# Three adaLN accumulations moved from the sparse and local attention pairs into the output stage of a two-layer trunk

## The chip, the cores and the metric

The kernel runs on one core of a Trainium2 chip. The metric is the device time of one execution in microseconds (us). A measurement of this kernel is the median of several executions on the same chip.

## What is computed

The reference is a two-layer trunk, batch 1, 256 tokens, width 2048, all in f32. Cut to what matters here:

```python
cond = silu(c)
for i in range(2):
    mod = cond @ ada_w[i] + ada_b[i]                    # 2048 x 12288 weights per layer
    sh1, sc1, g1, sh2, sc2, g2 = split(mod, 6)
    h = rmsnorm(x, norm_mix[i]) * (1 + sc1) + sh1
    y = nsa_mla_mixer(h, ...) if i % 2 == 0 else fox_mixer(h, ...)
    x = x + g1 * y
    h = rmsnorm(x, norm_ffn[i]) * (1 + sc2) + sh2
    x = x + g2 * swiglu(h, ...)
```

The mixer of layer 0 has eight heads of sparse attention (compressed, selected and window branch), eight latent-attention heads (MLA), and one output projection, `concatenate([o_nsa, o_mla]) @ w_out`, 2048 by 2048. The vector `sc2` of layer 0 is first needed after that projection, at the FFN's norm.

## The kernel before

**Weights.** Every weight comes in units of 1 MB (128 partitions by 2048 f32). SyncE issues one DMA per unit, in a fixed order, into a ring `RAW` of four slots (`RING = 4`; `load`, DMA lines 549 and 556). SyncE issues in order, and before it issues a unit it waits until the unit four places earlier in its order has been used up: a weight unit when VectorE has made its low part, an adaLN unit when VectorE has accumulated it. A weight unit is split for f32 accuracy: ScalarE copies its high part into `WHI` (line 685, `hi`), VectorE subtracts to get the low part `WLO` (line 1910, `lo`), and TensorE forms three products (high by high, low by high, high by low; lines 1161 to 1163, in the output stage 1654 to 1656). `WHI` and `WLO` have two buffers; `hi` of a unit waits until TensorE has used the unit two places earlier.

**adaLN.** The six vectors `cond @ ada_w` per layer are not formed on TensorE as ordinary products. A unit of kind "a" is one tile of 128 rows of the weights of one vector; VectorE multiplies it by the 128 values of `cond` and adds it to a 128 by 2048 accumulator `ACC` (`ada`, line 1920 for a vector's first tile, 1923 for the others). After 16 tiles TensorE sums `ACC` over the partitions with 16 f32 matmuls against ones (`finish`, line 1207), and VectorE adds bias and gain (`modulate`, lines 1946 and 1948). The tiles come in one order for the whole program, `ADA_ORDER`: 16 tiles of layer 0's first gate, 16 of its second scale, called `(0, SC2)`, then 16 of its second shift, and so on. All but one of the vectors share one accumulator, so a vector's first tile waits for the sum of the vector before. Which stage takes how many tiles is written by hand.

**Order around the change.** Nothing is scheduled by a planner: each engine's order is the order of its statements.

- *Pair stage.* Eight pairs of heads (four of the selected, four of the window branch). Per pair TensorE forms scores, the turned probabilities and the values (lines 1478, 1489, 1507 to 1510) and one unit of the compression weights (line 1458, a "row" unit, read straight from the ring); VectorE runs `logits(p)` (lines 2229 to 2234), one `ada`, and `outputs(p - 1)` (lines 2241 to 2254). Loads alternate: one row unit, one adaLN unit.
- *Latent stage.* Eight units of MLA weights, interleaved with adaLN units and with the compressed attention. It ends with `mla_unit(6)`, the sum of `(0, SC2)`, `mla_turn(5)` (line 1552), `mla_unit(7)`.
- *Output stage.* The first two of four column chunks of `w_out` are taken together: units `c0[0]`, `c1[0]`, `c0[1]`, ..., `c1[3]`, each in two halves (`out_unit(i, j, half)`, 12 products per half), and between the halves stand the four MLA pairs 8 to 11: `scores`, `turn_p`, `values` on TensorE, exponentials on ScalarE, `logits` and `outputs` (line 2259) on VectorE. `eo_turn(e)` (line 1640) transposes two heads of the attention output before their halves need them; `eo_turn(6)` needs `outputs(10)`, `eo_turn(7)` needs `outputs(11)`. Behind each weight unit come as many adaLN tiles as this table says:

```python
for n, count in enumerate((0, 1, 1, 1, 2, 1, 1, 2)):
    src, nk, cols, kt0 = rows(wout, 512 * (n % 2), 512)[n // 2]
    early[n % 2].append(plan.unit("w", src=src, nk=nk, cols=cols, kt0=kt0))
    self.out_ada.append([plan.unit("a") for _ in range(count)])
```

- *Rest of the projection.* `x_turn` (line 1257) transposes a finished part of the new `x` (VectorE lines 2400 and 2402 add the chunk), then chunks 2 and 3, whose first unit is called `c2[0]` here, run through lines 1161 to 1163.

Of the kernel before, what the change touches and what calls it, by code (L numbers as in the profile page):

```python
# [23 lines left out]
KT = D // P  # L24
EPS, NEG = 1e-6, -1e30
RING = 4
SH1, SC1, G1, SH2, SC2, G2 = range(6)
GATES = ((0, G1), (0, G2), (1, G1), (1, G2))
GATE_OF = {"out0": 0, "down00": 1, "down01": 1, "down02": 1, "out1": 2, "down10": 3, "down11": 3, "down12": 3}
N_CMP, CMP_LEN, CMP_STRIDE = 15, 32, 16  # L30
NSA_SCALE, MLA_SCALE, FOX_SCALE = 128 ** -0.5, 192 ** -0.5, 128 ** -0.5
# [163 lines left out]
class Machine:  # L195
# [157 lines left out]
    def make_plan(self, t):  # L353
# [20 lines left out]
        for g in range(4):  # L374
# [11 lines left out]

        self.even_in.append(plan.chunk("even_in", 7, [
            (tuple(win[:, a:b].rearrange("(k p) n -> p k n", p=P) for a, b in ((2560, 2584), (3608, 3672))), KT, 88, 0)], buf=0))
        self.cmp_in, self.nsa_ada = [[], []], []
        for i, n in enumerate(("nsa_cmp_w1_k", "nsa_cmp_w1_v")):  # L390
            for src, nk, cols, kt0 in rows(t[n][0], 0, 256, per=8, tiles=32):
                self.cmp_in[i].append(plan.unit("r", src=src, nk=nk, cols=cols, kt0=kt0))
                self.nsa_ada.append(plan.unit("a"))
        self.mla_in = ([plan.chunk("mla", i, rows(t["mla_w_uq"][0], 384 * i, 384, tiles=4), 1, buf=(i + 1) % 2) for i in range(4)]
                       + [plan.chunk("mla", 4 + i, rows(t["mla_w_ukv"][0], 512 * i, 512, tiles=4), (2, 2, 1, 1)[i], buf=(i + 1) % 2) for i in range(4)])
        early, self.out_ada, self.out_order = [[], []], [], []
        for n, count in enumerate((0, 1, 1, 1, 2, 1, 1, 2)):
            src, nk, cols, kt0 = rows(wout, 512 * (n % 2), 512)[n // 2]
            early[n % 2].append(plan.unit("w", src=src, nk=nk, cols=cols, kt0=kt0))
            self.out_ada.append([plan.unit("a") for _ in range(count)])  # L400
            self.out_order += [early[n % 2][-1]] + self.out_ada[-1]
# [89 lines left out]
            return ("st_copied", key)  # L491
        return ("y_read", key)

    def sum_bank(self, v):

        return 5 if v == (0, SC2) else 2 if v == (1, SC2) else 6

    def staged_by(self, key):

# [26 lines left out]
def sync_program(block, nc, t, out, m):  # L526

    @block.sync
    def _(sp):
# [76 lines left out]
                load(u)  # L606
        load_chunks(m.even_in[3:])
        cmp_units = m.cmp_in[0] + m.cmp_in[1]
        for n, (u, a) in enumerate(zip(cmp_units, m.nsa_ada)):
            load(u)  # L610
            load(a)
            if n == 1:
                wait("ss_ready", ("even_in", 6))
                for i, name in enumerate(("nsa_cmp_w2_k", "nsa_cmp_w2_v")):
                    m["w2c_full"].tick(sp.dma_start(m.W2C[:, i], t[name][0].rearrange("(k p) n -> p k n", p=P)), "all", 16)
# [527 lines left out]
def tensor_program(block, nc, t, out, m):  # L1143

    @block.tensor
    def _(pe):
        mm, turn = nc.tensor.matmul, nc.tensor.transpose

        def wait(name, key):
            pe.wait_ge(m[name].sem, m[name].at(key))  # L1150
# [47 lines left out]
        def finish(v, blocks=range(KT)):  # L1198

            if v in GATES:  # L1200
                vector_rows(v)
                return
            pe.wait_ge(m["ada_used"].sem, ADA_DONE[v])
            acc = m.adder(v)
            bank = m.sum_bank(v)
            for j in blocks:
                ins = mm(m.PS[:, bank, j:j + P], acc[:, P * j:P * j + P], m.ONE, start=True, stop=True)
            m["ada_sum"].tick(ins, (v, 3))

        def vector_rows(v):  # L1210
# [408 lines left out]
        cmp_values(1)  # L1619
        mla_unit(6)  # L1620
        wait("cmp_o", 1)
        finish((0, SC2))
        mla_turn(5)
        rope_turn(0)
        mla_unit(7)
# [3 lines left out]
        def eo_turn(e):  # L1629

            if e == 0:
                wait("heads_kept", ("mla", 6))
            elif e == 2:
                wait("qk_kept", ("mla", 7))
            else:
                wait("lo_split", ("eo", e - 1))
            wait(*(("o_ready", 4 + e) if e >= 4 else ("cmp_o", e // 2)))
            for j in range(2):
                for tb in range(2):
                    ins = turn(m.eo_half(e)[:, j, P * tb:P * tb + P], m.O[:, 2 * e + j, P * tb:P * tb + P], m.ID)  # L1640
            m["t_done"].tick(ins, ("eo", e))

        def out_unit(i, j, half):
            c, u = m.even_out[i], m.even_out[i].w[j]
            if j == half == 0:
                wait(*m.freed_by(c.before))
            wait("lo_split", ("eo", 2 * j + half))
            pe.wait_ge(m["lo_ready"].sem, u.n + 1)
            whi, wlo = (w[:, u.n % 2, :].rearrange("p (k n) -> p k n", n=512) for w in (m.WHI, m.WLO))
            for k in (2 * half, 2 * half + 1):  # L1650
                for tb in range(2):
                    xh, xl = (a[:, u.kt0 + k, P * tb:P * tb + P] for a in (m.GHI, m.GLO))
                    dst = m.acc(c.buf)[:, tb, :]
                    mm(dst, xh, whi[:, k, :], start=j == k == 0, stop=False)
                    mm(dst, xh, wlo[:, k, :], start=False, stop=False)
                    ins = mm(dst, xl, whi[:, k, :], start=False, stop=j == k == 3)
            if half:
                ins.then_inc(m["w_used"].sem, 1)

        eo_turn(0)  # L1660
        wait("sum_read", (0, SC2))
        wait("qk_kept", ("rope", 0))
        scores(8)
        mla_turn(6)
        rope_turn(2)
        eo_turn(1)
        mla_turn(7)
        out_unit(0, 0, 0)
        turn_p(8)
        eo_turn(2)  # L1670
        out_unit(0, 0, 1)
# [212 lines left out]
def vector_program(block, nc, t, out, m):  # L1884

    @block.vector
    def _(dve):
# [3 lines left out]
        def wait(name, key):  # L1891
            dve.wait_ge(m[name].sem, m[name].at(key))
# [32 lines left out]
        def finish(v):  # L1925

            layer, seg = v
            n = 2 * layer + (seg >= SH2)
            if v in GATES:
                wait("grow_bias", GATES.index(v))  # L1930
                wait("ada_sum", (v, 3))
                m["gate_summed"].tick(TT(m.GSUM, m.PS[:, 6, :], m.GSUM, ALU.add), GATES.index(v))
                return
            wait(*(("columns_done", v) if v in m.in_rows.values() else ("ada_sum", (v, 3))))
            modulate(layer, seg, n, m.PS[:, m.sum_bank(v), 0:KT])

        def modulate(layer, seg, n, total):
            bias = m.VC[:, V_ADA + 96 * layer + KT * seg:V_ADA + 96 * layer + KT * seg + KT]
# [330 lines left out]
        for p in range(8):  # L2269
            if p:  # L2270
                logits(p)
            ada(m.nsa_ada[p])
            if p:
                outputs(p - 1)

# [77 lines left out]
        for u in mla_ada[5]:  # L2353
            ada(u)
        lo(mla[7])
        finish((0, SC2))
        for u in mla_ada[6] + mla_ada[7]:
            ada(u)
        lo(c0[0])
        eo_low(0)  # L2360
        logits(8)
        eo_low(1)
        lo(c1[0])
        eo_low(2)
        ada(m.out_ada[1][0])
        outputs(8)
        logits(9)
        lo(c0[1])
        eo_low(3)
        ada(m.out_ada[2][0])  # L2370
        lo(c1[1])
        ada(m.out_ada[3][0])
        outputs(9)
        logits(10)
        eo_low(4)
        lo(c0[2])
        ada(m.out_ada[4][0])
        eo_low(5)
        lo(c1[2])
        ada(m.out_ada[4][1])  # L2380
        outputs(10)
        logits(11)
        lo(c0[3])
        eo_low(6)
        ada(m.out_ada[5][0])
        lo(c1[3])
        outputs(11)
        eo_low(7)
        for u in m.out_ada[6] + m.out_ada[7]:
            ada(u)  # L2390

        def residual(c):

# [352 lines left out]
```

## Time and profile before

| | before |
|---|---|
| median of 3 runs | 2523.28 us (2522.18 to 2525.64) |
| the profiled execution | 2522.75 us |
| its span in the profile | 2520.9 us |
| mean granted TensorE clock | 0.984 |
| busy share: TensorE, VectorE, ScalarE | 96 %, 67 %, 41 % |
| pair stage | about 272 to 318 us of the span |
| latent stage | about 318 to 388 us |
| output stage up to the last half unit | about 388 to 464 us |

Times in the trace are microseconds from the start of the span. A bracket behind a row is the idle time of that engine just before it and what ended it. A busy share is an average over stages with different limits: what a change in one stage is worth is read from the waits of that stage. TensorE's matmuls overlap one another, so the step from one start to the next is shorter than the duration of one.

### The profile page before, as it was taken

The numbers are of one execution on the slowest core, as the hardware profiler recorded it, in microseconds if no ns is written. First come the engines' busy times: TensorE is split into PE (matmuls) and PEld (weight loads), VectorE is DVE, ScalarE is ACT, GpSimd is POOL, SyncE is SP. The second block draws the span as 40 slices with busy tenths as digits, with TensorE's granted clock in tenths as the row PEclk, the third lists the DMA queues.
The fourth block names the chain that finished last, engine by engine and source line by source line (L and its number), as shares of the span: only waits on it lengthen the run. The fifth ranks groups of instructions, "written<-read, shape, count | busy, mean of one in ns | idle before, by whom it ended". The sixth has DMA issues, their size and how long they took to land.

```text
span 2520.9 us, 29144 instructions
## 1 busy us (share of the span) xinstructions
PE 2432.3 (96%) x11664; PEld 1987.8 (79%) x11664; DVE 1701.0 (67%) x1350; ACT 1030.0 (41%) x979; POOL 14.3 (1%) x29
## 2 busy tenths in 40 slices
PE   5899799999999999999999999999999999999998
PEld 3678687778878887888877888888788888888886
DVE  6879977886776667666766666777867554445446
ACT  2234434453333333333544444545434333333334
POOL 0000000000000000000000000000000000000000
PEclk8899989999999999999999999999999999999999
DMA  9979966867886878778788897998678656556553
GB/s 352 350 274 353 328 231 230 315 234 271 290 326 234 301 264 307 260 267 311 231 173 224 195 223 195 270 312 308 235 254 311 238 184 193 189 184 200 183 189 129
DMA packets 266837, 637.68 MB, mean 253 GB/s; under 512 B 16352, under 2 KB 27360, under 8 KB 245360
## 3 DMA queue, kind: packets, MB, share of 16 engines
q1 hardware_dynamic: 264800, 627.35, 75.4%
q0 software_dynamic: 1360, 6.33, 0.7%
q10 hardware_dynamic: 576, 2.59, 0.3%
q8 instruction: 71, 1.16, 0.2%
q14 instruction: 30, 0.25, 0.0%
HBM read 634.10 MB, written 2.13 MB: 252 GB/s over the span
## 4 chain that ended last, share of the span: by engine, by line
PE 84%; DVE 7%; DMA 4%; issue 3%; ACT 2%; SPq 0%; DVEq 0%; ACTq 0%
PE PS L1161 25%; PE PS L1163 25%; PE PS L1162 25%; DVE WLO L1910 2%; ACT WHI L685 1%; DVE ACC L1923 1%; DMA RAW<-in_fox_w_in 1%; DMA PRO<-in_ada_w 1%; DVE ACC L2029 1%; PE PS L1239 1%; PE PS L1747 1%; DMA RAW<-in_ada_w 1%; PE PS L1330 1%; PE PS L1331 1%; PE PS L1332 1%
## 5 line engine op out<-in xcount | busy, mean ns | idle before, releaser
L1161 PE MATMUL PS<-WHI,AHI 128*128 128x512 f32 x2024 | 796.4, 393 | 8.4 <-DVE WLO L1910 6.7
L1163 PE MATMUL PS<-WHI,ALO 128*128 128x512 f32 x2024 | 789.3, 390 | 0.0
L1162 PE MATMUL PS<-WLO,AHI 128*128 128x512 f32 x2024 | 788.7, 390 | 0.0
L1910 DVE TENSOR_TENSOR WLO<-RAW,WHI 128x2048 fp32r<-128x2048 f32 (+2 forms) x217 | 492.1, 2268 | 327.2 <-ACT WHI L685 327.1
L685 ACT ACTIVATE WHI<-RAW 128x2048 fp32r<-128x2048 f32 (+2 forms) x217 | 411.9, 1898 | 687.2 <-PE PS L1163 493.1
L2510 DVE TENSOR_TENSOR WLO<-RAW,WHI 128x2048 fp32r<-128x2048 f32 x174 | 398.8, 2292 | 350.8 <-ACT WHI L1002 350.8
L1002 ACT ACTIVATE WHI<-RAW 128x2048 fp32r<-128x2048 f32 x174 | 333.7, 1918 | 577.3 <-PE PS L1163 559.4
L1161 PEld LDWEIGHTS PS<-WHI,AHI 128*128 128x128 f32 x2024 | 380.8, 188 | 91.4 <-DVE WLO L1910 6.6
L1163 PEld LDWEIGHTS PS<-WHI,ALO 128*128 128x128 f32 x2024 | 380.5, 188 | 79.9
L1162 PEld LDWEIGHTS PS<-WLO,AHI 128*128 128x128 f32 x2024 | 380.9, 188 | 76.8
L1161 PE MATMUL PS<-WHI,GHI 128*128 128x512 f32 x864 | 340.5, 394 | 3.9 <-DVE WLO L1910 3.0
L1163 PE MATMUL PS<-WHI,GLO 128*128 128x512 f32 x864 | 337.1, 390 | 0.0
L1162 PE MATMUL PS<-WLO,GHI 128*128 128x512 f32 x864 | 337.0, 390 | 0.0
L1923 DVE SCALAR_TENSOR_TENSOR ACC<-RAW,COND,ACC 128x2048 f32<-128x2048 f32 x94 | 220.4, 2345 | 0.7
L1161 PEld LDWEIGHTS PS<-WHI,GHI 128*128 128x128 f32 x864 | 162.6, 188 | 45.3 <-issue 9.9
L1163 PEld LDWEIGHTS PS<-WHI,GLO 128*128 128x128 f32 x864 | 162.6, 188 | 34.4
L1162 PEld LDWEIGHTS PS<-WLO,GHI 128*128 128x128 f32 x864 | 162.6, 188 | 32.5
L2521 DVE SCALAR_TENSOR_TENSOR ACC<-RAW,COND,ACC 128x2048 f32<-128x2048 f32 x60 | 140.7, 2346 | 0.1
L867 ACT ACTIVATE L<-L,NM 128x128 f32<-128x128 f32 x80 | 35.4, 446 | 59.8 <-DVE NM L2234 59.8
L2029 DVE SCALAR_TENSOR_TENSOR ACC<-PRO,COND,ACC 128x512 f32<-128x512 f32 x60 | 45.0, 750 | 7.4 <-DMA PRO<-in_ada_w 5.7
L1330 PE MATMUL PS<-WHI,AHI 128*128 128x512 f32 x96 | 41.8, 436 | 6.9 <-DVE ALO L2014 6.7
L2400 DVE TENSOR_TENSOR TF<-PS,GROW 128x1024 f32<-128x1024 f32 x28 | 34.2, 1220 | 13.9 <-PE PS L1163 13.9
(339 smaller groups left out, 1724.1 us busy)
## 6 DMA issues: line engine op xcount, KB each, us to landing
RAW<-in_ffn_w SPq DMA_DIRECT2D x264, 1024.0 KB, 5.2
RAW<-in_ada_w SPq DMA_DIRECT2D x176, 1024.0 KB, 5.8
RAW<-in_fox_w_in SPq DMA_DIRECT2D x64, 1024.0 KB, 8.4
RAW<-in_even_w_in SPq DMA_DIRECT2D x28, 1024.0 KB, 7.2
PRO<-in_ada_w SPq DMA_DIRECT2D x16, 1024.0 KB, 12.5
RAW<-in_even_w_out SPq DMA_DIRECT2D x16, 1024.0 KB, 6.8
RAW<-in_fox_w_out SPq DMA_DIRECT2D x16, 1024.0 KB, 6.7
RAW<-in_nsa_cmp_w_k SPq DMA_DIRECT2D x4, 1024.0 KB, 6.8
```

Source lines behind the costliest of these rows:

```text
L685: A(m.w_view(m.WHI, u), m.w_view(m.RAW, u), ACT.Copy).then_inc(m["hi_ready"].sem, 1)
L867: m["exp_done"].tick(A(m.L[:, b, h, cols], m.L[:, b, h, cols], ACT.Exp, bias=m.NM[:, b, j:j + 1], accum_out=m.SM[:, b, j:j + 1]), p)
L1002: A(m.WHI[:, (up.w0 + j) % 2, :], m.RAW[:, (up.s0 + s) % RING, :], ACT.Copy).then_inc(m["hi_ready"].sem, 1)
L1161: mm(dst(tb), xh, whi[:, k, :], start=first and k == 0, stop=False)
L1162: mm(dst(tb), xh, wlo[:, k, :], start=False, stop=False)
L1163: ins = mm(dst(tb), xl, whi[:, k, :], start=False, stop=last and k == nk - 1)
L1330: mm(dst, xh, whi[:, k, :], start=kt == 0, stop=False)
L1910: TT(m.w_view(m.WLO, u), m.w_view(m.RAW, u), m.w_view(m.WHI, u).bitcast(F32), ALU.subtract).then_inc(m["lo_ready"].sem, 1)
L1923: STT(out=acc[:], in0=raw, scalar=m.COND[:, kt:kt + 1], in1=acc[:], op0=ALU.mult, op1=ALU.add).then_inc(m["ada_used"].sem, 1)
L2029: ins = STT(out=acc, in0=src, scalar=by, in1=acc, op0=ALU.mult, op1=ALU.add)
L2510: TT(m.WLO[:, (up.w0 + j) % 2, :], m.RAW[:, (up.s0 + s) % RING, :], m.WHI[:, (up.w0 + j) % 2, :].bitcast(F32), ALU.subtract).then_inc(m["l ...
L2521: STT(out=m.ACC[:], in0=m.RAW[:, slot, :], scalar=m.COND[:, col], in1=m.ACC[:], op0=ALU.mult, op1=ALU.add).then_inc(m["ada_used"].sem, 1)
```

## The change

The second scale `(0, SC2)` still takes 16 tiles. Before, eight of them were accumulated in the pair stage and eight in the latent stage. Now the pairs 1, 4 and 7 have no tile (`PAIRS_WITH_ADA`), five stay in the pairs, ten are in the latent stage (whose counts are the same, so two tiles that belonged to the second shift are the second scale's now), and the sixteenth is the first tile of the output stage. The output stage takes 12 tiles instead of 9, by the counts (1, 1, 2, 2, 2, 2, 1, 1). The second scale's sum on TensorE moves from the latent stage into the first half unit of the output stage, after six of its twelve products, and VectorE's `finish` behind `eo_low(1)`. The sum is written to other columns of a PSUM bank, 112 columns wide instead of 128. `values(11)` moves from behind `out_unit(1, 2, 1)` into its middle, and VectorE's order in the output stage is written anew around the 12 tiles.

```diff
+PAIRS_WITH_ADA = (0, 2, 3, 5, 6)
...
-                self.nsa_ada.append(plan.unit("a"))
+                pair = len(self.cmp_in[0]) + len(self.cmp_in[1]) - 1
+                if pair in PAIRS_WITH_ADA:
+                    self.nsa_ada[pair] = plan.unit("a")
...
-        for n, count in enumerate((0, 1, 1, 1, 2, 1, 1, 2)):
+        for n, count in enumerate((1, 1, 2, 2, 2, 2, 1, 1)):
...
-    def sum_bank(self, v):
-
-        return 5 if v == (0, SC2) else 2 if v == (1, SC2) else 6
+    def sum_room(self, v):
+
+        return self.PS[:, 5, 384:512] if v == (0, SC2) else self.PS[:, 2 if v == (1, SC2) else 6, 0:256]
...
-        for n, (u, a) in enumerate(zip(cmp_units, m.nsa_ada)):
+        for n, u in enumerate(cmp_units):
             load(u)
-            load(a)
+            if n in m.nsa_ada:
+                load(m.nsa_ada[n])
...
-            bank = m.sum_bank(v)
+            room = m.sum_room(v)
+            n = min(P, room.shape[1] - KT)
             for j in blocks:
-                ins = mm(m.PS[:, bank, j:j + P], acc[:, P * j:P * j + P], m.ONE, start=True, stop=True)
+                ins = mm(room[:, j:j + n], acc[:, P * j:P * j + P], m.ONE[:, 0:n], start=True, stop=True)
...
         mla_unit(6)
         wait("cmp_o", 1)
-        finish((0, SC2))
         mla_turn(5)
         rope_turn(0)
         mla_unit(7)
...
-        def out_unit(i, j, half):
+        def out_unit(i, j, half, within=lambda: None):
...
                     mm(dst, xh, whi[:, k, :], start=j == k == 0, stop=False)
                     mm(dst, xh, wlo[:, k, :], start=False, stop=False)
                     ins = mm(dst, xl, whi[:, k, :], start=False, stop=j == k == 3)
+                if k % 2 == 0:
+                    within()
             if half:
                 ins.then_inc(m["w_used"].sem, 1)
 
+        def mix_scale():
+            wait("l_ready", 8)
+            finish((0, SC2))
+
         eo_turn(0)
-        wait("sum_read", (0, SC2))
         wait("qk_kept", ("rope", 0))
...
-        out_unit(0, 0, 0)
+        out_unit(0, 0, 0, mix_scale)
+        wait("sum_read", (0, SC2))
         turn_p(8)
         eo_turn(2)
         out_unit(0, 0, 1)
...
         out_unit(1, 2, 0)
         turn_p(11)
-        out_unit(1, 2, 1)
-        values(11)
+        out_unit(1, 2, 1, lambda: values(11))
         out_unit(0, 3, 0)
         eo_turn(7)
         out_unit(1, 3, 0)
...
                 logits(p)
-            ada(m.nsa_ada[p])
+            if p in m.nsa_ada:
+                ada(m.nsa_ada[p])
             if p:
                 outputs(p - 1)
...
         lo(mla[7])
-        finish((0, SC2))
         for u in mla_ada[6] + mla_ada[7]:
             ada(u)
+        out_ada = m.out_ada
         lo(c0[0])
         eo_low(0)
+        ada(out_ada[0][0])
         logits(8)
         eo_low(1)
+        finish((0, SC2))
         lo(c1[0])
         eo_low(2)
-        ada(m.out_ada[1][0])
+        ada(out_ada[1][0])
         outputs(8)
         logits(9)
         lo(c0[1])
         eo_low(3)
-        ada(m.out_ada[2][0])
+        ada(out_ada[2][0])
         lo(c1[1])
-        ada(m.out_ada[3][0])
+        ada(out_ada[2][1])
         outputs(9)
         logits(10)
+        ada(out_ada[3][0])
         eo_low(4)
         lo(c0[2])
-        ada(m.out_ada[4][0])
+        ada(out_ada[3][1])
         eo_low(5)
+        ada(out_ada[4][0])
         lo(c1[2])
-        ada(m.out_ada[4][1])
+        ada(out_ada[4][1])
         outputs(10)
         logits(11)
+        ada(out_ada[5][0])
         lo(c0[3])
         eo_low(6)
-        ada(m.out_ada[5][0])
+        outputs(11)
+        ada(out_ada[5][1])
         lo(c1[3])
-        outputs(11)
+        ada(out_ada[6][0])
         eo_low(7)
-        for u in m.out_ada[6] + m.out_ada[7]:
-            ada(u)
+        ada(out_ada[7][0])
 
```

TensorE, end of the latent stage, before: the last products of `mla_unit(6)`, then the sum of the accumulator (line 1207, stationary `ACC`), `mla_turn(5)` (line 1552) and the rotary turns (line 1564).

```order
L1161 MATMUL PS<-WHI,CQH 128x512
L1162 MATMUL PS<-WLO,CQH 128x512
L1163 MATMUL PS<-WHI,CQL 128x512
L1207 MATMUL PS<-CON,ACC 128x128 x16
L1552 MATMUL PS<-CON,ST 128x128 x4
L1564 MATMUL PS<-CON,KRO 128x128 x2
L1564 MATMUL PS<-CON,S 128x128 x2
```

TensorE now, from the last turn of the latent heads (line 1557) into the first half unit of the output stage (lines 1658 to 1660):

```order
L1557 MATMUL PS<-CON,ST 128x128 x4
L1658 MATMUL PS<-WHI,GHI 128x512
L1659 MATMUL PS<-WLO,GHI 128x512
L1660 MATMUL PS<-WHI,GLO 128x512
L1658 MATMUL PS<-WHI,GHI 128x512
L1659 MATMUL PS<-WLO,GHI 128x512
L1660 MATMUL PS<-WHI,GLO 128x512
L1212 MATMUL PS<-CON,ACC 128x112 x16
L1658 MATMUL PS<-WHI,GHI 128x512
L1659 MATMUL PS<-WLO,GHI 128x512
L1660 MATMUL PS<-WHI,GLO 128x512
```

The sum (now line 1212) is gone from the latent stage, where `mla_turn(5)` follows `mla_unit(6)` at once, and stands among the products of the first output half unit.

VectorE, second half of the output stage, before: `eo_low(4)` (2014), `lo` of `c0[2]` (1910), a tile (1923), `eo_low(5)`, `lo` of `c1[2]`, a tile, then `outputs(10)` (2241, 2259) and the start of `logits(11)` (2219).

```order
L2014 TENSOR_TENSOR GLO<-PS,GHI 128x512
L1910 TENSOR_TENSOR WLO<-RAW,WHI 128x2048
L1923 SCALAR_TENSOR_TENSOR ACC<-RAW,COND,ACC 128x2048
L2014 TENSOR_TENSOR GLO<-PS,GHI 128x512
L1910 TENSOR_TENSOR WLO<-RAW,WHI 128x2048
L1923 SCALAR_TENSOR_TENSOR ACC<-RAW,COND,ACC 128x2048
L2241 RECIPROCAL RC<-SM 128x4
L2259 TENSOR_TENSOR O<-PS,RC 128x512
L2219 TENSOR_SCALAR L<-PS 128x2x128
```

The same place now, with `lo` at line 1919, tiles at 1932, `eo_low` at 2023 and `outputs(10)` at 2250 and 2268:

```order
L1932 SCALAR_TENSOR_TENSOR ACC<-RAW,COND,ACC 128x2048
L2023 TENSOR_TENSOR GLO<-PS,GHI 128x512
L1919 TENSOR_TENSOR WLO<-RAW,WHI 128x2048
L1932 SCALAR_TENSOR_TENSOR ACC<-RAW,COND,ACC 128x2048
L2023 TENSOR_TENSOR GLO<-PS,GHI 128x512
L1932 SCALAR_TENSOR_TENSOR ACC<-RAW,COND,ACC 128x2048
L1919 TENSOR_TENSOR WLO<-RAW,WHI 128x2048
L1932 SCALAR_TENSOR_TENSOR ACC<-RAW,COND,ACC 128x2048
L2250 RECIPROCAL RC<-SM 128x4
L2268 TENSOR_TENSOR O<-PS,RC 128x512
L2228 TENSOR_SCALAR L<-PS 128x2x128
```

Two more tiles stand here: one ahead of `eo_low(4)`, and one between `eo_low(5)` and `lo` of `c1[2]`. The tile behind `lo` of `c0[2]` is now the one that stands four places ahead of `c1[2]` in the order of the loads (`out_ada[3][1]`, `c0[2]`, two tiles, `c1[2]`); before, that place was held by the tile ahead of `outputs(9)` (`out_ada[3][0]`).

## Rows read from the trace of the kernel before

**Rows 1.** Profile page, engines and the chain that ended last.

```profile
PE 2432.3 (96%) x11664; PEld 1987.8 (79%) x11664; DVE 1701.0 (67%) x1350; ACT 1030.0 (41%) x979; POOL 14.3 (1%) x29
...
PE 84%; DVE 7%; DMA 4%; issue 3%; ACT 2%; SPq 0%; DVEq 0%; ACTq 0%
```

**Rows 2.** Timeline (start us, duration us, engine, line, operation), VectorE, fifth pair.

```profile
294.07 2.35 DVE L1923 SCALAR_TENSOR_TENSOR ACC<-RAW,COND,ACC 128x2048 f32<-128x2048 f32 x1
296.34 0.17 DVE L2241 RECIPROCAL RC<-SM 128x4 f32<-128x4 f32 x1
```

**Rows 3.** Timeline, TensorE and VectorE, second pair.

```profile
278.75 0.39 PE L1510 MATMUL PS<-NV,PT 128*128 128x128 f32 x2
...
279.25 1.13 DVE L2252 TENSOR_SCALAR O<-PS,RC 128x128 f32<-128x128 f32 x4
```

**Rows 4.** Timeline, TensorE, after the last pair.

```profile
315.66 0.51 PE L1507 MATMUL PS<-NV,PT 128*128 128x128 f32 x2 [1.19 <-ACT PT L877]
```

**Rows 5.** Timeline, SyncE, TensorE and ScalarE, end of the latent stage.

```profile
372.95 0.38 SPq L556 DMA_DIRECT2D RAW<-in_mla_w_ukv  x1
...
375.53 3.81 PE L1207 MATMUL PS<-CON,ACC 128*128 128x128 f32 x32 [0.45 <-DVE ACC L1923]
381.09 0.66 PE L1552 MATMUL PS<-CON,ST 128*128 128x128 f32 x4 [1.76 <-ACT ST L893]
...
378.16 1.91 ACT L685 ACTIVATE WHI<-RAW 128x2048 fp32r<-128x2048 f32 x1 [15.26 <-DMA RAW<-in_mla_w_ukv]
```

**Rows 6.** Timeline, VectorE, start of the output stage.

```profile
393.16 0.42 DVE L2219 TENSOR_SCALAR L<-PS 128x256 f32<-128x256 f32 x1 [2.61 <-PE PS L1480]
```

**Rows 7.** Timeline, SyncE and ScalarE, loads of the output stage.

```profile
421.67 0.38 SPq L556 DMA_DIRECT2D RAW<-in_even_w_out  x1
459.76 0.38 SPq L556 DMA_DIRECT2D RAW<-in_even_w_out  x1
...
464.78 1.91 ACT L685 ACTIVATE WHI<-RAW 128x2048 fp32r<-128x2048 f32 x1 [8.03 <-DMA RAW<-in_even_w_out]
```

**Rows 8.** Timeline, VectorE, third and fourth quarter of the output stage.

```profile
429.06 2.29 DVE L1910 TENSOR_TENSOR WLO<-RAW,WHI 128x2048 fp32r<-128x2048 f32 x1 [1.11 <-ACT WHI L685]
431.27 2.34 DVE L1923 SCALAR_TENSOR_TENSOR ACC<-RAW,COND,ACC 128x2048 f32<-128x2048 f32 x1
...
439.88 0.69 DVE L2259 TENSOR_TENSOR O<-PS,RC 128x512 f32<-128x512 f32 x1
```

**Rows 9.** Timeline, TensorE, last third of the output stage.

```profile
443.41 0.60 PE L1640 MATMUL PS<-CON,O 128*128 128x128 f32 x4
...
446.62 0.82 PE L1489 MATMUL PS<-CON,L 128*128 128x128 f32 x6
...
455.49 0.63 PE L1640 MATMUL PS<-CON,O 128*128 128x128 f32 x4 [1.23 <-DVE O L2259]
...
467.09 1.09 PE L1257 MATMUL PS<-CON,X 128*128 128x128 f32 x8 [2.78 <-DVE X L2402]
...
469.38 0.57 PE L1161 MATMUL PS<-WHI,GHI 128*128 128x512 f32 x1 [1.20 <-DVE WLO L1910]
```

**Rows 10.** Timeline, ScalarE, the copies behind the last exponentials.

```profile
444.78 1.90 ACT L685 ACTIVATE WHI<-RAW 128x2048 fp32r<-128x2048 f32 x1
446.59 0.57 ACT L696 ACTIVATE GHI<-PS 128x512 fp32r<-128x512 f32 x1
447.48 0.82 ACT L877 ACTIVATE PT<-PS 128x768 f32<-128x768 f32 x1 [0.32 <-PE PS L1489]
```

**Rows 11.** Timeline, VectorE, first residual of the output stage.

```profile
464.56 1.22 DVE L2400 TENSOR_TENSOR TF<-PS,GROW 128x1024 f32<-128x1024 f32 x1
```

**Rows 12.** Windows: us, PE, PEld, DVE, ACT, POOL busy, granted clock, DMA, GB/s.

```profile
375.00:380.00 5.00, 3.88 (x33) 3.65 (x32) 0.38 (x1) 1.84 (x2) 0.00 (x0) 1.00 1.03 405
...
470.00:475.00 5.00, 5.00 (x17) 3.98 (x17) 4.97 (x4) 3.10 (x5) 0.00 (x0) 0.70 0.94 354
```

**Rows 13.** Profile page, DMA issues, the output weights.

```profile
RAW<-in_even_w_out SPq DMA_DIRECT2D x16, 1024.0 KB, 6.8
```

More of the change, by code:

```diff
@@ L388, in make_plan @@
             (tuple(win[:, a:b].rearrange("(k p) n -> p k n", p=P) for a, b in ((2560, 2584), (3608, 3672))), KT, 88, 0)], buf=0))
-        self.cmp_in, self.nsa_ada = [[], []], []
+        self.cmp_in, self.nsa_ada = [[], []], {}
         for i, n in enumerate(("nsa_cmp_w1_k", "nsa_cmp_w1_v")):
@@ L1934, in finish @@
             wait(*(("columns_done", v) if v in m.in_rows.values() else ("ada_sum", (v, 3))))
-            modulate(layer, seg, n, m.PS[:, m.sum_bank(v), 0:KT])
+            modulate(layer, seg, n, m.PS[:, 6, 0:KT] if v in m.in_rows.values() else m.sum_room(v)[:, 0:KT])
         def modulate(layer, seg, n, total):
```

## The prediction

> **What bounds the kernel now.** I read the page first: TensorE is busy 96 % of the span, and 84 % of the chain that ended last is its work [rows 1]. So the reader should ask of each edit only whether TensorE gets more work, or waits longer or shorter. In the stages that the change touches I then read the timeline engine by engine, looking at what ends each wait: VectorE in the pair stage [rows 2, 3], ScalarE and a load at the end of the latent stage [rows 4, 5], nothing in most of the output stage, where TensorE itself is the bound, and three waits near its end, 1.23, 2.78 and 1.20 us, all for VectorE [rows 9]. About 0.2 % (5.0 us) is what a measurement can tell from no change here: 2518.2 to 2528.3 us.
>
> **Pairs: -2.3 us.** One tile holds VectorE for 2.27 us, start to next start [rows 2]. In the fifth pair (number 4) nothing but the tile stands between the logits and the outputs, which run without idle time, so its removal shortens the pair by the whole 2.27. In the second pair (number 1) the outputs start at 279.25, right as TensorE ends the values that they read (278.75 + 0.39) [rows 3]; without the tile VectorE would wait for them: 0. After the last pair (number 7) TensorE waits for ScalarE's copy of the turned probabilities, which does not pass through the tile [rows 4]: 0. Bounds: 0, if TensorE's own work of a pair takes over, and 3 x 2.27 = 6.8. I take one tile, since a row names the cover of the other two. SyncE issues three DMAs fewer there and three more later; an issue is 0.4 us on a queue that waits for slots most of the time [rows 5, 7]: nothing.
>
> **The sum: +3.5 us.** On TensorE it takes 3.81 us in the latent stage, and behind it TensorE is still idle for 1.76 us, because ScalarE copies the last latent weight only at 378.16, after a load issued at 372.95 [rows 5]. The load waits for a slot, not for the sum. So taking the sum away there saves nothing; `mla_turn(5)` starts as late as before, and TensorE is now idle for some 6.1 us in a row (0.45 + 3.81 + 1.76). In the output half unit it stands among products that never wait, so there it costs its length: 3.81 x 112/128 = 3.3 if it goes by columns, 3.8 if it doesn't; I take 3.5. Its accumulator is complete in time: the sixteenth tile (2.27) fits in VectorE's 2.61 us of idle time before `logits(8)` [rows 6].
>
> **Two or three waits in place of one: +5.8 us.** A new tile hides in the output stage as long as VectorE is not waited for, which holds for the first half. The place where it ends is `c1[2]`. Before, its load went out at 421.67, when an early tile freed the slot [rows 7]. Now the slot is freed by the tile behind `lo` of `c0[2]`. I work on the old clock, leaving out a shift common to all engines: `lo` at 429.06, that tile from 431.27 to 433.5 [rows 8], load out at 433.6, in place 5.0 us later, as the load of 459.76 was for the copy at 464.78 [rows 7], so 438.6; copy 1.9, `lo` 2.2, a tile 2.3, and `outputs(10)` 0.9 [rows 2, 7, 8] end at 445.9, some 446.1 with the hand-offs between engines. `eo_turn(6)` needs them and stood at 443.41 [rows 9]: a wait of 2.7. Then `logits(11)` and the exponentials: before, `outputs(10)` ended at 440.57 and the exponentials 4.2 later, at 444.78 [rows 8, 10]; now at 450.3, while `turn_p(11)`, 3.2 behind `eo_turn(6)` [rows 9], would come at 449.3: 1.0. `values(11)` used to have a whole half unit ahead of it, now half of one (6 products at some 0.23 = 1.4). ScalarE meanwhile copies a weight, a half of `GHI` and the turned tile, 1.8 + 0.6 + 0.8 [rows 10], against 0.7 of turns and 1.4 of products: 1.0. Behind that the copy of `c1[3]` waits for its buffer until `out_unit(1, 2, 1)` ends, then 1.9 and 2.2 for `lo`, against 2.75 + 0.5 of products and turns: 0.9, and 0.2 for hand-offs. Sum 5.8. Bounds: 0, if the load comes as early as before, and 5.8 + 1.8 = 7.6, by the median landing of these loads, 6.8 us [rows 13]; I take 5.0, because that row is the same kind of load, of the same stage and out of the same queue. The Trainium skill (DMA: Bandwidth & Descriptors, Anatomy of one DMA) fits a transfer as about 2.0 us plus its bytes over 436 GB/s, an estimate of 4.4 us for 1 MB. By that the first wait and the sum would be 0.6 lower; the measured 5.0 decides.
>
> **Tail: -4.1 us.** Three tiles stood behind `eo_low(7)` and held up the residual, which started at 464.56 [rows 11]. Now one is left there, and `outputs(11)` comes ahead of `lo` of `c1[3]`. So the 1.23 before `eo_turn(7)` and the 2.78 before `x_turn` go [rows 9]. Late next is `lo` of `c2[0]`: its buffer comes free one half unit (2.75) before the end, then residual 2 x 1.2 and `lo` 2.3 on VectorE [rows 8, 11] end 2.0 us after the last product, against 1.1 of turns [rows 9]: 1.0 to 1.2 of wait, as the 1.20 now. Say -4.1. If VectorE were late by another tile, 2.3 of it would stay.
>
> **The clock: 0.** After the waits of 2.78 and 1.20 TensorE ran at 1.2 GHz: the granted clock of 470 to 475 is 0.70, which is 3 us at half speed there, with a little before it, and so some 1.6 us lost [rows 9, 12]. With only some 1.1 of idle time left there I take that back: -1.6. But the latent stage, granted 1.00 from 375 to 380 because the sum runs then [rows 12], now has 6.1 us of idle time, twice the 2.78 that was enough: another such stretch over `mla_unit(7)`, +1.6; bounds 0 and 3.3 (two stretches). The Trainium skill (TensorE: Matmul & The Clock Gate, HAM oscillation) speaks against this part of the change: it warns that a burst of matmuls behind a wait starts throttled, and prices it at half of the throttled time. The trace agrees: some 1.6 lost in some 3.3 us [rows 12].
>
> **Sum.** -2.3 + 3.5 + 5.8 - 4.1 - 1.6 + 1.6 = +2.9 against the profiled execution's 2522.75, which is 0.5 below the median: **2525.7 us**. Nothing behind the output stage changes.
>
> **Rivals.** *Slower: the load of `c1[2]` lands late.* If it takes the median 6.8 instead of 5.0, TensorE waits 4.5 instead of 2.7 before `eo_turn(6)`, long enough for a fall of the clock like the one after 2.78: + 1.8 + 1.6, so 2529.1 us. It decides from about 6 us of landing time. For it: the median, and that the output stage now carries more loads; against it: rows 7. With two slow stretches in the latent stage it would be 2530.8. *The pairs pay in full.* If all three tiles count, 4.5 more goes: 2521.2. For it: the outputs and logits of neighbouring pairs run on VectorE without idle time. Against it: the values [rows 3] and ScalarE [rows 4] are there already. *The new waits do not come*, since the tiles run earlier than I place them: without the 5.8, 2519.9. Against it: `lo` of `c0[2]` had to wait for ScalarE before [rows 8], and the tile stands behind it. With the pairs in full as well it is 2515.4, and faster.
>
> **Chances.** Forecast 0.58; late load 0.24; pairs in full 0.08; no new waits 0.05; both of these 0.05. The forecast's own terms spread over 2524 to 2529 (the second clock stretch, the bound of the sum), with some 0.08 of it above 2528.3. Slower: 0.24 + 0.08 = 0.32. Faster: the last case and a little of the one before, 0.07. Same: 0.61. The range goes from 2520.3, between the two cheaper cases, to 2531.0, the late load with both clock terms.
>
> **What would show it.** Right: outputs and logits of pairs 4 and 5 about 2.3 us closer; no matmul for 6 us ahead of `mla_turn(5)`, and half-speed products after it; the sum at 3.3 to 3.8 us with no wait before it; the load of `c1[2]` issued right after a tile and TensorE waiting 2 to 3 us for VectorE before `eo_turn(6)`, then about 1 before `turn_p(11)`, `values(11)` and `c1[3]`; no wait before `eo_turn(7)` and `x_turn`. Wrong: a load of `c1[2]` that goes out ahead of that tile, a sum that waits, or TensorE at full clock through the latent stage.

## The result and the profile after

| | before | changed |
|---|---|---|
| median | 2521.79 us (12 runs, 2516.3 to 2525.87) | 2526.80 us (12 runs, 2523.03 to 2531.43) |
| ratio, 95 % interval | 1 | 1.0021 (1.0012 to 1.0029) |
| span of the profiled execution | 2520.9 us | 2527.1 us |

The changed kernel is 0.2 % slower, some 5.3 us (3.0 to 7.3), at the bound of what can be told from no change. The forecast was 2525.7 us, +2.9. The time is forecast better than the change: the execution that the forecast starts from, 2522.75, lies 1.0 above the median of the 12, and +2.9 is just under the interval of the measured change.

VectorE in the pair stage of the changed kernel (timeline; start, duration, engine, line, operation), to be held against [rows 2] and [rows 3]:

```profile
279.59 1.13 DVE L2261 TENSOR_SCALAR O<-PS,RC 128x128 f32<-128x128 f32 x4 [3.15 <-PE PS L1515]
...
290.85 0.17 DVE L2250 RECIPROCAL RC<-SM 128x4 f32<-128x4 f32 x1
294.40 0.17 DVE L2250 RECIPROCAL RC<-SM 128x4 f32<-128x4 f32 x1
...
316.71 1.12 DVE L2263 SCALAR_TENSOR_TENSOR O<-PS,RC,O 128x128 f32<-128x128 f32 x4 [1.61 <-PE PS L1515]
```

and the last outputs of the kernel before:

```profile
318.40 1.13 DVE L2254 SCALAR_TENSOR_TENSOR O<-PS,RC,O 128x128 f32<-128x128 f32 x4 [1.10 <-PE PS L1510]
```

Without its tile the second pair only waits: the outputs start at 279.59 (279.25 before), after 3.15 us of waiting for TensorE. The fifth pair is 290.85 to 294.40, 3.55 us; a pair with a tile takes 5.8. After the last pair VectorE waits for TensorE again, 1.61 us instead of 1.10. One of three tiles pays.

TensorE from the end of the latent stage into the output stage, changed kernel:

```profile
376.61 1.09 PE L1557 MATMUL PS<-CON,ST 128*128 128x128 f32 x4 [4.16 <-ACT ST L897]
...
392.83 0.50 PE L1658 MATMUL PS<-WHI,GHI 128*128 128x512 f32 x1
...
394.33 3.72 PE L1212 MATMUL PS<-CON,ACC 128*128 128x112 f32 x32
397.82 0.48 PE L1658 MATMUL PS<-WHI,GHI 128*128 128x512 f32 x1
```

and the first product of the output stage before, for the distance to 381.09 [rows 5]:

```profile
395.38 0.50 PE L1654 MATMUL PS<-WHI,GHI 128*128 128x512 f32 x1
```

The sum takes 3.49 us to the start of the next product, from 394.33 to 397.82, with no wait ahead of it. Where it stood TensorE is idle for 4.16 us. From `mla_turn(5)` to the first output product it is 16.22 us (392.83 - 376.61) instead of 14.29 (395.38 - 381.09). The windows of the changed kernel (us; PE, PEld, DVE, ACT, POOL busy; granted clock; DMA share; GB/s) say why:

```profile
360.00:370.00 10.00, 8.96 (x43) 7.31 (x41) 9.79 (x9) 0.84 (x2) 0.00 (x0) 0.83 0.07 4
370.00:380.00 10.00, 5.84 (x23) 4.78 (x22) 5.34 (x3) 4.17 (x5) 0.00 (x0) 0.76 0.80 310
380.00:390.00 10.00, 10.00 (x44) 7.38 (x43) 7.36 (x5) 4.13 (x7) 0.00 (x0) 0.90 0.90 340
440.00:450.00 10.00, 7.42 (x27) 5.42 (x28) 8.23 (x11) 2.32 (x4) 0.00 (x0) 0.85 0.67 246
```

The granted clock is 0.76 from 370 to 380 and 0.90 from 380 to 390, where it was 1.00 [rows 12]. It had also fallen before, over `mla_unit(6)` (0.83 from 360 to 370), and it falls once more after 440.

The load of `c1[2]`, ScalarE's copy of it, and VectorE around them (timeline of the changed kernel):

```profile
434.68 0.38 SPq L559 DMA_DIRECT2D RAW<-in_even_w_out  x1
...
439.73 1.91 ACT L689 ACTIVATE WHI<-RAW 128x2048 fp32r<-128x2048 f32 x1 [5.32 <-DMA RAW<-in_even_w_out]
...
432.31 2.34 DVE L1932 SCALAR_TENSOR_TENSOR ACC<-RAW,COND,ACC 128x2048 f32<-128x2048 f32 x1
...
441.67 2.29 DVE L1919 TENSOR_TENSOR WLO<-RAW,WHI 128x2048 fp32r<-128x2048 f32 x1 [4.16 <-ACT WHI L689]
...
446.35 0.69 DVE L2268 TENSOR_TENSOR O<-PS,RC 128x512 f32<-128x512 f32 x1
```

The load goes out at 434.68, as the tile that starts at 432.31 ends, and the copy that waits for it starts 5.05 us later. Before, the load went out at 421.67 [rows 7]. TensorE behind it, to be held against [rows 9]:

```profile
447.18 1.09 PE L1644 MATMUL PS<-CON,O 128*128 128x128 f32 x4 [2.58 <-DVE O L2268]
451.89 0.82 PE L1494 MATMUL PS<-CON,L 128*128 128x128 f32 x6
454.46 0.49 PE L1512 MATMUL PS<-MV,PT 128*128 128x128 f32 x2 [0.37 <-ACT PT L881]
...
460.03 0.60 PE L1644 MATMUL PS<-CON,O 128*128 128x128 f32 x4
461.94 0.47 PE L1658 MATMUL PS<-WHI,GHI 128*128 128x512 f32 x1 [1.31 <-DVE WLO L1919]
...
470.30 1.10 PE L1262 MATMUL PS<-CON,X 128*128 128x128 f32 x8
472.59 0.47 PE L1165 MATMUL PS<-WHI,GHI 128*128 128x512 f32 x1 [1.20 <-DVE WLO L1919]
...
498.75 0.47 PE L1165 MATMUL PS<-WHI,GHI 128*128 128x512 f32 x1 [1.71 <-DVE WLO L1919]
```

A wait of 2.58 us stands before `eo_turn(6)`, and its transposes run at half speed (1.09 us, 0.60 before). The waits of 1.23 and 2.78 are gone. The last row, the first product of the fourth chunk, has a wait that the kernel before does not have:

```profile
494.88 0.47 PE L1161 MATMUL PS<-WHI,GHI 128*128 128x512 f32 x1
```

### The profile page after: what moved, and what is told of

It reads as the page before. It is cut to its first block, busy times and chain, and to the rows that moved or that the text cites. A ratio compares the mean times of both kernels' runs of the same rounds, so it can differ in the third digit from the quotient of the medians.

```text
span 2527.1 us, 29143 instructions
## 1 busy us (share of the span) xinstructions
PE 2432.1 (96%) x11664; PEld 1986.0 (79%) x11664; DVE 1701.1 (67%) x1350; ACT 1029.8 (41%) x979; POOL 13.6 (1%) x29
## 4 chain that ended last, share of the span: by engine, by line
PE 79%; DVE 9%; DMA 6%; issue 3%; ACT 3%; SPq 0%; DVEq 0%; ACTq 0%
PE PS L1165 24%; PE PS L1167 23%; PE PS L1166 23%; DVE WLO L1919 2%; ACT WHI L689 2%; DMA RAW<-in_fox_w_in 2%; DVE ACC L1932 1%; DMA RAW<-in_even_w_out 1%; DMA PRO<-in_ada_w 1%; DVE ACC L2038 1%; DMA RAW<-in_even_w_in 1%; PE PS L1756 1%; DMA RAW<-in_ada_w 1%; PE PS L1244 1%; PE PS L1335 1%
## 5 line engine op out<-in xcount | busy, mean ns | idle before, releaser
L1919 DVE TENSOR_TENSOR WLO<-RAW,WHI 128x2048 fp32r<-128x2048 f32 (+2 forms) x217 | 492.1, 2268 | 330.1 <-ACT WHI L689 328.0
```

What stands on the lines that cost most here:

```text
L1919: TT(m.w_view(m.WLO, u), m.w_view(m.RAW, u), m.w_view(m.WHI, u).bitcast(F32), ALU.subtract).then_inc(m["lo_ready"].sem, 1)
```

## Experiments

All ratios are to the kernel before, run on the same chip as the kernel in question; the changed kernel is 1.0021.

### e1: the slot of the late load freed earlier

```diff
-for n, count in enumerate((1, 1, 2, 2, 2, 2, 1, 1)):
+for n, count in enumerate((1, 2, 2, 1, 2, 2, 1, 1)):
         outputs(8)
+        ada(out_ada[1][1])
...
-        ada(out_ada[3][1])
+        ada(out_ada[4][0])
         eo_low(5)
-        ada(out_ada[4][0])
```

> The changed kernel with one adaLN tile of the output stage moved earlier (counts 1, 2, 2, 1, 2, 2, 1, 1), so that the slot of c1[2] is freed by the tile ahead of eo_low(4) and not by the one behind lo of c0[2]. My theory (the load of c1[2] goes out too late because its slot is freed late): the load goes out about 6 us earlier, the wait of 2.58 us before eo_turn(6) and the half-speed stretch behind it (1.5 us) are gone, and the time falls by 3 to 5 us against the changed kernel, so a ratio to the kernel before of 0.9998 to 1.0010. Rival (the transfers of that stage are late because more of them are under way, whatever the order): the wait before eo_turn(6) stays above 1.5 us and the ratio stays near 1.002.

Measured: 1.0001 (0.9992 to 1.0011). SyncE and TensorE of e1:

```profile
430.45 0.38 SPq L559 DMA_DIRECT2D RAW<-in_even_w_out  x1
...
446.69 0.60 PE L1644 MATMUL PS<-CON,O 128*128 128x128 f32 x4
449.90 0.82 PE L1494 MATMUL PS<-CON,L 128*128 128x128 f32 x6
...
459.32 0.47 PE L1658 MATMUL PS<-WHI,GHI 128*128 128x512 f32 x1 [1.30 <-DVE WLO L1919]
```

The load goes out 16.2 us before `eo_turn(6)` starts (446.69 - 430.45); in the changed kernel it was 9.9 before TensorE got there (447.18 - 2.58 - 434.68). No wait is left there, and the 3.2 us to `turn_p(11)` are back. By the ratios, whose intervals do not overlap, this one place is worth some 5 us, about the whole loss of the change; the traces agree with 4.8 (from the first output product to the third chunk 74.92 us in e1, 79.76 in the changed kernel). The slot's order was the cause, not the traffic. The wait before `c1[3]` stays, 1.30 after 1.31: it does not come from the late load.

### e2: other pairs without a tile

```diff
-PAIRS_WITH_ADA = (0, 2, 3, 5, 6)
+PAIRS_WITH_ADA = (0, 1, 3, 5, 7)
```

> The changed kernel with the tiles of pairs 2, 4 and 6 left out of the pair stage instead of those of pairs 1, 4 and 7. My theory (a tile in an inner pair costs VectorE's whole 2.27 us, a tile in pair 1 or 7 nothing, because TensorE or ScalarE is waited for there): the last outputs of the pair stage come 4 to 4.6 us earlier than in the changed kernel, and the time falls by about that, to a ratio to the kernel before of about 1.0003. Rival (every tile taken out of the pairs is worth about 0.75 us, a third of what the stage gained, or TensorE and the loads bound the stage by now): the pair stage ends within 1 us of the changed kernel's, ratio near 1.002.

Measured: 1.0007 (0.9996 to 1.0018). VectorE in e2, the reciprocals of three pairs in a row:

```profile
286.95 0.17 DVE L2250 RECIPROCAL RC<-SM 128x4 f32<-128x4 f32 x1
290.50 0.17 DVE L2250 RECIPROCAL RC<-SM 128x4 f32<-128x4 f32 x1
...
296.34 0.17 DVE L2250 RECIPROCAL RC<-SM 128x4 f32<-128x4 f32 x1
```

Pairs without a tile take 3.55 us, pairs with one 5.84, and the last outputs start at 309.60, 43.7 us behind the first pair's logits, against 48.5 in the changed kernel. That is 4.8 us sooner, a little more than expected. By the ratios 3.5 us arrive, less than expected, and the intervals of e2 and the changed kernel overlap. That VectorE gains by tiles of inner pairs is shown by the rows; how much of it reaches the whole time is not told apart from noise.

### e3 and e4: the sum cut to one matmul, in the place before and in the new one

```diff
             for j in blocks:
+            for j in (range(1) if v == (0, SC2) else blocks):
```

(The first line goes.) In e3 this stands in the kernel before, in e4 in the changed one.

> The kernel before with only one of the 16 matmuls of the second scale's sum in the latent stage (the other 15 blocks of that sum are left out). My theory: the sum is hidden behind the wait for the last latent weight, so nothing is saved; TensorE is idle for about 5.9 us instead, and its clock falls to 1.2 GHz over mla_unit(7), so the first product of the output stage comes 1 to 2 us later after mla_turn(5) than before (14.3 us from one to the other before), and the time is 0 to 2 us above the kernel before. Rival (the sum stood on the path): 3.5 us less. Second rival (the clock does not mind this idle stretch): no change at all, granted clock 1.0 from 375 to 390.

> The changed kernel with only one of the 16 matmuls of the second scale's sum inside the first output half unit (the other 15 blocks are left out). My theory: TensorE never waits there, so the sum costs its length, and leaving 15 of 16 out brings eo_turn(6)'s predecessors 3.3 us forward; the wait before eo_turn(6) follows, because VectorE's chain is paced by the same products. The time falls by about 3.3 us against the changed kernel, ratio to the kernel before about 1.0008. Rival (the sum is absorbed by the waits before eo_turn(6)): that wait grows by 2 to 3.3 us and the time stays near 1.002.

Measured: e3 1.0010 (1.0000 to 1.0020), e4 1.0011 (1.0000 to 1.0021). TensorE of e3:

```profile
376.87 1.12 PE L1552 MATMUL PS<-CON,ST 128*128 128x128 f32 x4 [4.17 <-ACT ST L893]
...
393.00 0.49 PE L1654 MATMUL PS<-WHI,GHI 128*128 128x512 f32 x1
```

Without the sum in its old place the kernel is not faster, if anything slower: 16.13 us from turn to first product instead of 14.29. In the new place, leaving it out saves about 2.5 us by the ratios (1.0021 to 1.0011), the intervals of which overlap; TensorE of e4:

```profile
443.30 1.09 PE L1644 MATMUL PS<-CON,O 128*128 128x128 f32 x4 [3.02 <-DVE O L2268]
```

From the first output product (391.87 in e4) to `eo_turn(6)` it is 51.43 us instead of 54.35, so 2.9 of the 3.3 arrive, and 0.4 goes into a longer wait. So the sum was free where it stood and costs nearly its length where it went.

### e5: work put into the idle stretch

```diff
         wait("cmp_o", 1)
+        for j in range(16):
+            mm(m.PS[:, 5, j:j + P], m.ID, m.ONE, start=True, stop=True)
         mla_turn(5)
```

> The changed kernel with 16 matmuls of constants (identity by ones, into columns that nobody reads) in the place in the latent stage that the sum has left. My theory (the idle stretch there costs clock, and work that fills it is free): the granted clock stays at 1.00 from 370 to 390, the first product of the output stage comes 14.3 us after mla_turn(5) as in the kernel before, not 16.2, and the time falls by 1 to 2 us against the changed kernel: ratio to the kernel before 1.0013 to 1.0017. Rival (the filler delays mla_turn(5), or the clock falls all the same): 16 us from turn to product, ratio 1.002 or more.

Measured: 1.0023 (1.0013 to 1.0032), no gain. The window of e5:

```profile
370.00:380.00 10.00, 7.57 (x44) 6.45 (x43) 5.94 (x3) 5.80 (x7) 0.00 (x0) 0.83 0.75 272
```

The clock fell there all the same, and from turn to first product it was 15.66 us. My theory that filling the stretch pays fell here. In e7, below, the same filler went with a clock of 1.00 and 14.30 us; in e9 it did not (15.17), and even e8, which has the sum itself in that place, took 15.71. With work in the stretch the distance from turn to first product was 14.3 us in three of six traces (the kernel before, e6, e7) and 15.2 to 15.7 in the other three; in all six traces without it (the changed kernel, e1 to e4, e10; e3 has one matmul of 16 there) it was 15.0 to 16.2. Whether the clock falls over `mla_unit(7)` behind such work differs from one profiled execution to the next.

### e6 and e8: the helpful part alone

The kernel before, with the sum and all eight pair tiles in place; only the output stage is changed. The diff is e6's; in e8 the tile (6, 0) stands behind `lo(c1[3])` instead of ahead of it.

```diff
-for n, count in enumerate((0, 1, 1, 1, 2, 1, 1, 2)):
+for n, count in enumerate((0, 2, 1, 1, 2, 1, 1, 1)):
...
         logits(11)
+        ada(m.out_ada[5][0])
         lo(c0[3])
         eo_low(6)
-        ada(m.out_ada[5][0])
-        lo(c1[3])
         outputs(11)
+        ada(m.out_ada[6][0])
+        lo(c1[3])
         eo_low(7)
-        for u in m.out_ada[6] + m.out_ada[7]:
-            ada(u)
+        ada(m.out_ada[7][0])
```

(The tiles ahead of it move up by one, as in e1.)

> The kernel before, with the sum where it was and all eight tiles in the pairs, but the nine tiles of the output stage spread as (0, 2, 1, 1, 2, 1, 1, 1) and outputs(11) ahead of lo of c1[3]: the part of the change that helps, alone. My theory: the waits of 1.23 us before eo_turn(7) and 2.78 us before x_turn go, no new wait comes before eo_turn(6), and the half-speed stretch behind x_turn goes with them: 4 to 5.7 us less than the kernel before, ratio 0.9978 to 0.9985. Rival (the first unit of the third chunk is late anyway, because its load or its low part is): at most 1.5 us less, ratio above 0.9994.

Measured: 0.9996 (0.9987 to 1.0005). VectorE, then TensorE, of e6:

```profile
451.17 2.34 DVE L1923 SCALAR_TENSOR_TENSOR ACC<-RAW,COND,ACC 128x2048 f32<-128x2048 f32 x1
453.43 2.28 DVE L1910 TENSOR_TENSOR WLO<-RAW,WHI 128x2048 fp32r<-128x2048 f32 x1
...
455.86 0.47 PE L1654 MATMUL PS<-WHI,GHI 128*128 128x512 f32 x1 [2.23 <-DVE WLO L1910]
```

A miss, by my own order: the tile at 451.17 stands ahead of a `lo` whose input was ready (ScalarE's copy ran from 449.21 to 451.13), and TensorE waits 2.23 us. So e8:

> The kernel before with the tiles of the output stage spread and outputs(11) moved as in e6, but with the tile (6, 0) behind lo of c1[3] instead of ahead of it. My theory (in e6 that tile stood between outputs(11) and lo of c1[3], whose high part was ready 2.3 us earlier, and cost 2.23 us of wait and a half-speed stretch): lo of c1[3] follows outputs(11) at once, no wait of over 0.5 us remains before eo_turn(7), the first products of c1[3] and x_turn; from the first output product to the first product of the third chunk 71.5 to 72 us (74.0 before, 73.7 in e6), and a ratio to the kernel before of 0.9978 to 0.9990. Rival (the loads of the third and fourth chunk take it back): the stretch shrinks but waits of 1 to 2 us appear behind it, ratio 0.9993 or more.

Measured: 0.9984 (0.9975 to 0.9993). TensorE of e8:

```profile
453.63 0.60 PE L1640 MATMUL PS<-CON,O 128*128 128x128 f32 x4
...
462.59 1.09 PE L1257 MATMUL PS<-CON,X 128*128 128x128 f32 x8
464.88 0.47 PE L1161 MATMUL PS<-WHI,GHI 128*128 128x512 f32 x1 [1.20 <-DVE WLO L1910]
...
489.94 0.47 PE L1161 MATMUL PS<-WHI,GHI 128*128 128x512 f32 x1 [0.62 <-DVE WLO L1910]
```

No wait is left between the first output product and `x_turn`. From the first output product (394.91) to the third chunk it is 69.97 us; before 74.00 (395.38 to 469.38); 71.5 to 72 was expected. 0.62 comes back at the fourth chunk.

### e7, e9, e10: all corrections together

e7 is the changed kernel with the edits of e1, e2 and e5. e9 takes `values(11)` back behind its unit and moves a tile from behind `outputs(11)` to ahead of it; e10 is e9 without the filler.

```diff
-        out_unit(1, 2, 1, lambda: values(11))
+        out_unit(1, 2, 1)
+        values(11)
...
+        ada(out_ada[5][1])
         outputs(11)
-        ada(out_ada[5][1])
         lo(c1[3])
```

> The changed kernel with all three corrections: the earlier tile ahead of c1[2], the tiles left out of pairs 2, 4 and 6, and the filler in the latent stage. My theory adds the gains seen one by one (about 5, 3.5 and 1.5 us against the changed kernel's 1.0021): ratio to the kernel before 0.9970 to 0.9990. Rival (the gains share one cover and the loads of the third and fourth chunk take them back): ratio 0.9995 or more, with new waits for loads behind the output stage.

> The kernel of e7 with values(11) behind out_unit(1, 2, 1), as in the kernel before, and lo of c1[3] right behind outputs(11). My theory (values(11) inside the unit holds the weight buffer 1.35 us longer, which the copy for c1[3] waits for): the wait of 1.3 us before the first product of c1[3] falls under 0.5 us, ratio to the kernel before 0.9970 to 0.9985. Rival: a wait before eo_turn(7) of 1 us or more takes its place, ratio as in e7 (0.9982) or above.

> The kernel of e9 without the filler in the latent stage. If the idle stretch there costs clock each time, the granted clock falls below 0.9 between 365 and 385 and the first output product comes 1 to 2 us later after mla_turn(5) than in e9, ratio 0.0004 to 0.0008 above e9's. Rival (e5: the filler is worth nothing): the same ratio as e9 within 0.0003.

Measured: e7 0.9982 (0.9972 to 0.9991), e9 0.9976 (0.9966 to 0.9986), e10 0.9972 (0.9961 to 0.9983). ScalarE's copy of `c1[3]` and its first product in e7, and in e9:

```profile
445.99 1.92 ACT L689 ACTIVATE WHI<-RAW 128x2048 fp32r<-128x2048 f32 x1 [3.35 <-PE PS L1662]
...
450.38 0.47 PE L1660 MATMUL PS<-WHI,GHI 128*128 128x512 f32 x1 [1.31 <-DVE WLO L1921]
```

```profile
450.24 1.92 ACT L689 ACTIVATE WHI<-RAW 128x2048 fp32r<-128x2048 f32 x1 [2.17 <-DMA RAW<-in_even_w_out]
...
455.12 0.47 PE L1660 MATMUL PS<-WHI,GHI 128*128 128x512 f32 x1 [0.62 <-DVE WLO L1922]
```

The wait falls by half, not quite as far as expected. In e7 the copy waits for TensorE to leave the buffer, as the theory has it; in e9 it waits for its load. What the moved tile adds was not told apart. The ratios of e7 and e9 overlap, so the gain in time is not shown. e10 without the filler is no slower than e9, although its clock fell further (0.66; in e9 0.83):

```profile
370.00:380.00 10.00, 6.22 (x25) 5.37 (x26) 7.15 (x4) 6.58 (x8) 0.00 (x0) 0.66 0.70 249
```

so the filler is worth nothing that can be measured. e10 beats both kernels: 2514.9 us, by the ratios some 7 us under the kernel before and 12 under the changed one.

## Why the prediction was right

**Pairs, forecast -2.3.** Right, and for the reason given: from the second pair's outputs (279.25, then 279.59) to the last ones (318.40 and 316.71) 2.0 us were saved, and e2 shows VectorE saving a tile's whole time in inner pairs (3.55 us for 5.84). The rival "all three tiles pay" is refuted by the 2.0 and by the waits of 3.15 and 1.61 us.

**Sum, forecast +3.5.** Measured 3.49, with no wait; by e4, 2.9 of it arrive at `eo_turn(6)`. It does not go by columns: the 16 matmuls last 3.72 us with 112 columns and 3.81 with 128 [rows 5]. That taking it out of the latent stage saves nothing is shown by e3.

**New waits, forecast +5.8.** The cause of the wait before `eo_turn(6)` and of what follows from it is shown by e1; the wait before `c1[3]` stays there and has its own cause (e7, e9). The first wait was 2.58 (forecast 2.7), and the load landed in 5.05 us (forecast 5.0), which refutes the rival of the late load with its 6.8. The next ones came out otherwise: no wait before `turn_p(11)` (1.0), 0.37 before `values(11)` (1.0), 1.31 before `c1[3]` (0.9 and 0.2). Their place was taken by a fall of the clock behind the 2.58, which I had only given to the rival of the late load: `eo_turn(6)` to `turn_p(11)` took 4.71 us (451.89 - 447.18) instead of 3.21. The sum is 2.58 + 1.50 + 0.37 + 1.31 = 5.8. That is not luck alone, as TensorE of e2 shows, where the same wait was not followed by a fall of the clock:

```profile
441.35 0.63 PE L1644 MATMUL PS<-CON,O 128*128 128x128 f32 x4 [2.64 <-DVE O L2268]
445.40 0.87 PE L1494 MATMUL PS<-CON,L 128*128 128x128 f32 x6 [0.66 <-ACT L L871]
448.67 0.49 PE L1512 MATMUL PS<-MV,PT 128*128 128x128 f32 x2 [1.02 <-ACT PT L881]
456.15 0.47 PE L1658 MATMUL PS<-WHI,GHI 128*128 128x512 f32 x1 [1.30 <-DVE WLO L1919]
```

Here, and to 0.2 us the same in e5, all the forecast's waits stand, 5.6 in sum (2.7, 1.0, 1.0 and 1.1 were expected). They also refute the rival without new waits. From the first output product to the third chunk it is 79.83 us in e2, 80.00 in e5 and 79.76 in the changed kernel: the engines that TensorE waits for set the pace, and what it loses at half speed it no longer waits.

**Tail, forecast -4.1.** 1.23 and 2.78 are gone and 1.20 stayed, so -4.0. e8, which has this part alone, takes 4.0 off the same stretch and is 0.9984 of the time before.

**Clock, forecast 0.** The half-speed stretch behind `x_turn` is gone: nine products from 469.38 took 3.7 us, now 2.2 (472.59 to 474.75), -1.6, but that gain did not arrive (see below). Over `mla_unit(7)` +1.93 came in its place (forecast +1.6). But the idle time ahead of it was 4.2 us, not 6.1, since `mla_turn(5)` moved by -4.5 (376.61 - 381.09) instead of -2.3. The windows over the compressed attention, of the kernel before and then of the changed one, show the reason: a half-speed stretch fell on it before and not in this execution of the changed kernel, where one came only behind it, over `mla_unit(6)`.

```profile
355.00:360.00 5.00, 4.51 (x22) 3.87 (x23) 2.12 (x2) 1.49 (x3) 0.00 (x0) 0.70 1.01 363
360.00:365.00 5.00, 5.00 (x16) 3.92 (x15) 4.76 (x13) 2.90 (x4) 0.00 (x0) 0.62 0.09 39
```

```profile
355.00:360.00 5.00, 5.00 (x27) 4.16 (x26) 3.74 (x10) 2.53 (x3) 0.00 (x0) 1.00 0.72 254
360.00:365.00 5.00, 4.17 (x28) 3.48 (x26) 4.90 (x7) 0.84 (x2) 0.00 (x0) 1.00 0.00 0
```

VectorE, which waits there for TensorE's values, then reached the tile that frees the slot of the last latent weight 4.5 us earlier (366.11 against 370.58), and the load of that weight went out 4.5 us earlier too (368.48 against 372.95); 2.0 of this are the pairs'. From the last outputs of the pairs to `mla_turn(5)` it is 61.1 to 62.7 us in the five traces whose granted clock is below 0.85 in two windows of 5 us in a row over the compressed attention (the kernel before, e1, e2, e9, e10), and 58.3 to 59.9 in the other seven. Among these are e6 and e8, whose order of work is that of the kernel before up to there. So some 2.4 us of the two traces' difference belong to one execution and not to the change. The fall over `mla_unit(7)` came in all six traces without work ahead of `mla_turn(5)` and in three of six with it, as said under e5: a likely cost of the change, and not a sure one.

Added up, the two traces differ by -2.0 (pairs), -2.4 (this stretch), +1.9 (`mla_unit(7)`) and +5.8 (from the first output product to the third chunk, 79.76 against 74.00), +3.2 at the third chunk (472.59 against 469.38), and +3.9 at the fourth.

**The step that failed** is "Nothing behind the output stage changes", and with it the -1.6 for the clock, which was counted as if it reached the end. The third and fourth chunk got waits of 0.25 and 1.71, and the fourth chunk's first product came 3.9 us late (498.75 against 494.88). From the third chunk's first product to the fourth's it is 26.16 us, 25.50 before, although the half-speed stretch is gone. The two traces with that stretch, the kernel before and e3, have 25.5 and no wait at the fourth chunk; the ten without it have 24.9 to 27.2 and a wait there of 0.4 to 1.8. The fourth chunk's weight waits for its load, which went out at 486.48 (483.30 before), to ScalarE's copy:

```profile
494.37 1.92 ACT L689 ACTIVATE WHI<-RAW 128x2048 fp32r<-128x2048 f32 x1 [7.17 <-DMA RAW<-in_even_w_out]
```

That the loads set the pace there and TensorE, no longer slowed, reaches them too early fits all twelve traces and is argued only: no run moves these loads alone. What sets the size of that wait was not tried. With -1.6 kept out and 0.7 more for the later data, the forecast's +2.9 would have been +5.2.

The other 2.3 us by which the two spans differ arose behind this stage, where the order of the work is the same. In the twelve traces that rest, from one early product of the FFN (548.98 before, 552.88 in the changed kernel) to the end, lasts 1970.4 to 1975.7 us, so 2.3 cannot be told from scatter.

## What to carry to other kernels

Before moving small work along a ring of load slots, list for each weight which item frees its slot, and look up when that item runs: one tile behind a late `lo`, holding the slot of a weight needed early, cost 5 us here, and moving one tile two places ahead in the order of the loads repaired it. Work that stands in a wait is free; moved into a busy stretch it costs its length. Time won back on one engine counts only as far as the next wait: here the 1.6 us of clock behind `x_turn` went into waits for the next weights. And what is taken from a stage pays only where no other engine is waited for: take it from the inner turns of a loop, not from its ends.

## What I had not expected of the hardware

The fall of TensorE's clock is not set by the kernel alone: the same filler in the same idle stretch went with a granted clock of 1.00 from 370 to 380 in e7 and of 0.83 in e5 and e9. A wait of 2.58 us before `eo_turn(6)` brought a half-speed stretch in the changed kernel, and one of 3.02 in e4, while one of 2.64 in e2 (row at 441.35 above) and one of 2.51 in e5 brought none: the transposes behind it took 0.63 us there, not 1.09.
